# When two engines split the weight pieces: order around three stage boundaries of a two-block transformer kernel

## Chip, cores and metric

The kernel runs on one core of a Trainium2 chip. The metric is the device time of one execution in microseconds (us). A profiled execution gives the rows below; it has a time of its own, which is set beside those of the unprofiled runs.

## What is computed

Two blocks of two layers each, on 512 tokens of width 1024, all in float32. The first block, per layer: half of a gated FFN, an attention (stick-breaking in layer 0, a sliding window of 128 in layer 1), half of a second FFN.

```
for i in range(DEPTH):
    x = x + 0.5 * swiglu(rms_norm(x, norm_gains[i, 0]), ffn_w_gate_up[i, 0], ffn_w_down[i, 0])
    h = rms_norm(x, norm_gains[i, 1])
    x = x + (stick_breaking_attention | sliding_window_attention)(h, ...)   # ends in "o @ w_out"
    x = x + 0.5 * swiglu(rms_norm(x, norm_gains[i, 2]), ffn_w_gate_up[i, 1], ffn_w_down[i, 1])
```

The second block adds two gated mixers (differential attention, windowed attention) over the same x and 256 context tokens, with shifts and scales from a modulation product, and a last norm. The change touches nothing of the second block.

## The kernel before

**Layout.** Everything is transposed: x lies as eight tiles of 128 features by 512 tokens. A weight piece is 128 x 1024 float32: the eight 128 x 128 blocks that make one output tile of 128 features (L439 to L441 multiply them with the eight input tiles).

**Three passes.** To keep float32 accuracy each operand is split in a rounded high part and a low rest. `split_hi` (L427, ScalarE, the copy at L430) makes wh from raw, `split_lo` (L432, VectorE, L434) makes wl = raw - wh. `three_pass` issues low x high (L439), high x low (L440), high x high (L441), so a piece is 24 matmuls of 512 columns.

**The ring.** There are four slots for split pieces (wh, wl) and two for raw ones. `load` (L413 to L425, on SP's queue) waits until the piece two before has been split, `split_hi` waits for the landing and for `product` of the piece four before in its slot, `project` (L443) waits for `lo_done` and raises `product` with its last matmul. Pieces are numbered through a stage: `half(st, t)` is piece t of stage st; where t runs past the last one it names the first pieces of the next stage.

**Norm.** A norm that precedes an FFN or an attention of the first block is "late": the matmuls run on x times the gain, and the result is multiplied by 1/rms, which is made meanwhile: `square` (ScalarE, L474), `add_square` (VectorE, a copy at L486 for tile 0 and a sum at L488 for the others), `mean` (TensorE, L734, a matmul with a constant matrix that waits for the eighth sum), `root` (ScalarE: a table load, logarithm L1418, exponential L1420, a table load).

**The start.** `first_norm` on ScalarE (L1383) splits piece 0, makes the high parts of the scaled input (L1387) with the split of piece 1 after the fourth, then all eight squares, then the copy of the mask constants (L1394). VectorE has the matching low parts and sums (L2025). The first FFN's `two(0, ...)` (L1477, L2156) begins with the splits of pieces 2 and 3; then comes `root`, then silu of the gate tile and the split of piece 4. TensorE (`ffn`, L748) does half of piece 0, half of piece 1, the rest of 0, the mean, the rest of 1, then 2, 3 and a loop over the other pieces. In the first FFN VectorE also works off modulation products, whose rows POOL's queue loads.

**Stick-breaking and its output projection.** `pair(i)` handles two heads. In the last one, pair 7, TensorE does seven eighths of the projection's pieces 0 and 1, the running sums (L835, L839), four eighths of piece 2, the product with the values for the first head, three eighths more, and the product for the second head. ScalarE and VectorE split piece 2 of the projection at the end of pair 7, after the last `weights` (exponential L1538 and high part L1541; low part L2267).

**`out_projection`.** For each of eight tiles n, ScalarE: the split of a piece ahead, `gained_hi` (scaled input for the next norm, L1408), `square`; VectorE: the low part of that split, `gained_lo` and `add_square` of tile n - 1 (L2061, L488), then `residual` (L2114), which waits for product n and adds the tile to x. The residual of tile n also frees the accumulation bank that TensorE uses for tile n + 4. Both engines execute in order. In the projection after the sliding window there are also a square and a sum of a context tile per step (L494, L501). `st.ahead` (L191) says how many pieces had been split before the stage: 3 after stick-breaking, 4 after the sliding window, 2 in the two others. The condition at L1977 and L2736 starts the splits in the stage with piece n + 2 at step n, as soon as n + 2 is at least `st.ahead`.

Of the kernel before, what the change touches and what calls it, by code (L numbers as in the profile page):

```python
# [153 lines left out]
def make_plan():  # L154
    plan = Plan()

    def norm(gain, **kw):
        late = kw.pop("late", False)
        plan.stage("norm", gain=gain, count=("norm",) if late else ("norm", "xf"), **kw)
        plan.stages[-1].late = late  # L160
        if late and plan.stages[-2].kind in ("ffn", "out"):
            plan.stages[-2].tail = plan.stages[-1]

    def ffn(layer, j):
        norm(24 * layer + 16 * j, late=True)
        plan.stage("ffn", lead=2 * FT + FT, layer=layer, j=j, count=("ffn", "res"))

    plan.stage("setup", count=("res",))
    ffn(0, 0)
    norm(8, late=True)  # L170
    plan.stage("sb", fixed=3, times=8)
    plan.stage("out", lead=8, w="sb", count=("res",))
    ffn(0, 1)
    ffn(1, 0)
    norm(24 + 8, late=True)
    plan.stage("sw", lead=2, fixed=2, times=4)
    plan.stage("out", lead=8, w="sw", count=("res", "cres"))
    ffn(1, 1)
    norm(48, mod=True, layer=0, who="c")
    norm(48, mod=True, layer=0)  # L180
    plan.stage("diff", fixed=4, times=8)
    plan.stage("out", lead=8, w="o0", gated=True, layer=0, ctx=True, count=("res", "cres"))
    norm(56, mod=True, layer=1, who="c")
    norm(56, mod=True, layer=1)
    plan.stage("band", lead=4, fixed=4, times=4)
    plan.stage("out", lead=8, w="o1", gated=True, layer=1, count=("res",))
    norm(64, who="final")
    plan.stage("end")
    for st in plan.stages:
        if st.kind == "out":  # L190
            st.ahead, st.done, st.banks = {"sb": (3, (7, 7, 7, 0), (7, 6, 2, 3)), "sw": (4, (7, 7, 7, 7), (6, 1, 2, 3)),  # L191
                                           "o0": (2, (0, 0, 0, 0), (0, 1, 2, 3)),
                                           "o1": (2, (0, 0, 0, 0), (0, 1, 2, 3))}[st.w]
    return plan

def build_program(nc, a, y_out):
# [27 lines left out]
    with ExitStack() as ctx:  # L224
# [497 lines left out]
        def _(pe):  # L722
# [25 lines left out]
            def ffn(st):  # L748
                f, m = st.n["ffn"], st.before["norm"] - 1

                def bank_free(t):
                    if f:
                        pe.wait_ge(xup_done, START + 8 * (st.before["res"] - 1) + 5 + t)

                bank_free(0)
                if f:
                    project(pe, *half(st, 0), ps[:, 0, :], act_h, act_l, norm=m)
                else:
                    project(pe, *half(st, 0), ps[:, 0, :], act_h, act_l, ks=range(0, 4), norm=m)
                bank_free(1)  # L760
                project(pe, *half(st, 1), ps[:, 1, :], act_h, act_l, ks=range(0, 4))
                if f == 0:
                    project(pe, *half(st, 0), ps[:, 0, :], act_h, act_l, ks=range(4, 8), norm=m)
                pe.wait_ge(const_in, 16 * 2)
                mean(st.norm, 4)
                project(pe, *half(st, 1), ps[:, 1, :], act_h, act_l, ks=range(4, 8))
                for t in (2, 3):
                    bank_free(t)
                    project(pe, *half(st, t), ps[:, t, :], act_h, act_l)
                with pe.Fori(1, FT // 2) as i:  # L770
                    for t in range(4):
                        slot, n = half(st, t, i)
                        pe.wait_ge((gr_done, ur_done)[t % 2], START + i * 2 + (FT * f + t // 2 - 1))
                        project(pe, slot, n, ps[:, t, :], act_h, act_l)

                def down(t, it, ks, first=False, final=False):

                    slots = [half(st, 2 * FT + t + u, it) for u in range(2)]
                    for slot, n in slots:
                        pe.wait_ge(lo_done[slot], START + n + 1)  # L780
                    for n in range(KT):
                        if first and n == 4:
                            pe.wait_ge(ur_done, START + FT * (f + 1))
                        for u in range(2):
                            last = three_pass(pe, ps[:, (4 + n) % 8, :], wtile(wl, slots[u][0], n),
                                              wtile(wh, slots[u][0], n), h_l[:, ks[u], :], h_h[:, ks[u], :],
                                              first and u == 0, final and u == 1)
                            if n == KT - 1:
                                last.then_inc(product[slots[u][0]], 1)
                        if final and n < KT - 1:  # L790
                            last.then_inc(down_done, 1)

                pe.wait_ge(hlo_done, START + FT * f + FT - 2)
                down(0, 0, (0, 1), first=True)
                pe.wait_ge(hlo_done, START + FT * (f + 1))
                with pe.Fori(0, 4) as i:
                    down(2, i, (i * 4 + 2, i * 4 + 3))
                    down(4, i, (i * 4 + 4, i * 4 + 5))
                down(18, 0, (18, 19))
                down(20, 0, (20, 21), final=True)  # L800
# [574 lines left out]
        def _(act):  # L1375
# [7 lines left out]
            def first_norm(st):  # L1383
                split_hi(act, *half(st.following, 0))
                for k in range(KT):
                    act.wait_ge(x_in[k], 16)
                    act.activation(act_h[:, k, :], x[:, k, :], ACT.Identity,  # L1387
                                   scale=vec[:, st.gain + k:st.gain + k + 1]).then_inc(xhi_done, 1)
                    if k == 3:
                        split_hi(act, *half(st.following, 1))  # L1390
                for n in range(KT):
                    square(act, stages[0], n)
                act.wait_ge(const_in, 16 * 2)
                act.activation(kr[:, :, :].rearrange("p a b -> p (a b)"), krows, ACT.Copy).then_inc(consts_done, 1)  # L1394
# [70 lines left out]
            def ffn(st):  # L1465
                f = st.n["ffn"]
# [8 lines left out]
                    act.activation(h_h[:, i * 2 + u, :], tmp[:, 2 + u, :], ACT.Copy).then_inc(hhi_done, 1)  # L1475

                def two(i, first):  # L1477
                    split_hi(act, *half(st, 2, i))
                    split_hi(act, *half(st, 3, i))
                    if first:  # L1480
                        root(st.norm)
                    silu(0, i)
                    split_hi(act, *half(st, 4, i))
                    h_hi(0, i)
                    split_hi(act, *half(st, 5, i))
                    silu(1, i)
                    h_hi(1, i)
# [21 lines left out]
            def stick_breaking(st):  # L1509
# [33 lines left out]
                def pair(i, nxt):  # L1543
# [4 lines left out]
                    if nxt:  # L1548
                        q_hi(i + 1)
                        split_hi(act, *loop_half(st, 2, i + 1))  # L1550
                        k_hi(i + 1)
                    weights(i, 0)
                    weights(i, 1)
                    if nxt:
# [1 line left out]
                        v_hi(i + 1)  # L1556
                        split_hi(act, *loop_half(st, 1, i + 2))
                    else:
                        split_hi(act, *half(st.following, 2))
                    act.wait_ge(B.pv, START + i + 1)  # L1560
                    act.activation(o_h[:, i, :], ps[:, 6 if nxt else 0, :], ACT.Copy).then_inc(B.oh, 1)

# [411 lines left out]

            def out_projection(st):
                for n in range(KT):
                    if n + 2 >= st.ahead and (n < 6 or more(st)):  # L1977
                        split_hi(act, *half(st, n + 2))
                    if st.tail:
                        gained_hi(st.tail, n)  # L1980
                    square(act, st, n)
# [26 lines left out]
        def _(dve):  # L2008
# [16 lines left out]
            def first_norm(st):  # L2025
                split_lo(dve, *half(st.following, 0))
                for k in range(KT):
# [2 lines left out]
                    gained_lo(st, k)  # L2030
                    if k == 3:
                        split_lo(dve, *half(st.following, 1))
                for n in range(KT):
                    add_square(dve, stages[0], n)
                dve.wait_ge(consts_done, 2)
# [81 lines left out]
            def ffn(st):  # L2117
# [35 lines left out]
                                                        1.0, 0.0, ALU.mult, ALU.add, mpart[:, f, n, v:v + 1])  # L2153
                    last.then_inc(mod_used, 1)

                def two(i, extra):  # L2156
                    split_lo(dve, *half(st, 2, i))
                    split_lo(dve, *half(st, 3, i))
                    gate_scaled(0, i)
                    up_scaled(0, i)  # L2160
                    if extra:
# [13 lines left out]

                if f < 2:
                    for i in range(FT // 2):
                        two(i, i > 0)
                else:
                    with dve.Fori(0, FT // 2) as i:  # L2180
                        two(i, False)
# [35 lines left out]
            def stick_breaking(st):  # L2217
# [52 lines left out]
                def pair(i, nxt):  # L2270
# [6 lines left out]
                    if nxt:  # L2277
# [2 lines left out]
                        split_lo(dve, *loop_half(st, 2, i + 1))  # L2280
                        k_scaled(i + 1)
                        k_lo(i + 1)
                    weights(i, 0)
                    if nxt:
                        v_scaled(i + 1)
# [3 lines left out]
                        v_lo(i + 1)  # L2289
                        split_lo(dve, *loop_half(st, 1, i + 2))  # L2290
                    else:
                        split_lo(dve, *half(st.following, 2))
                    dve.wait_ge(B.oh, START + i + 1)
                    dve.tensor_tensor(o_l[:, i, :], ps[:, 6 if nxt else 0, :], f32(o_h[:, i, :]),
                                      ALU.subtract).then_inc(B.ol, 1)
# [435 lines left out]
            def out_projection(st):  # L2731
# [1 line left out]
                    dve.wait_ge(ctx_in, 16)  # L2733
                    dve.nop().then_inc(cup_done, KT)
                for n in range(KT):
                    if n + 2 >= st.ahead and (n < 6 or more(st)):  # L2736
                        split_lo(dve, *half(st, n + 2))
                    if n:
                        if st.tail:
                            gained_lo(st.tail, n - 1)  # L2740
# [105 lines left out]
```

## Time and profile before

| | us |
|---|---|
| median of 3 runs | 2899.4 (2897.13 to 2899.71) |
| the profiled execution | 2898.55 |
| its span | 2896.8 |
| TensorE busy | 2774.8 (96%) |
| VectorE busy | 1630.3 (56%) |
| ScalarE busy | 1137.9 (39%) |
| POOL busy | 156.0 (5%) |

The span is what lies between the first and the last instruction of the program; 1.75 us of the profiled execution lie outside it. TensorE's busy time covers nearly all of the span, but it counts matmuls at their modelled length, slow ones as long ones. The chain of work that ended last lies on TensorE for 86%, on VectorE for 6% and on ScalarE for 5% of the span.

### The profile page before, as it was taken

How to read it: one execution, taken by the hardware profiler on the slowest of the kernel's cores; microseconds unless marked ns; L12 is line 12 of the kernel's file. 1: busy time of each engine (PE TensorE's matmuls, PEld its weight loads, DVE VectorE, ACT ScalarE, POOL GpSimd, SP SyncE). 2: the span in 40 equal slices, each digit the busy share in tenths (PEclk: the TensorE clock that was granted, in tenths of full speed). 3: DMA queues.
4: the chain of work that ended last, by engine and by line, in shares of the span. 5: the costliest groups of instructions: out<-in, count | busy, mean ns of one | idle time of the engine just before them, and what ended most of it. 6: DMA issues, size and time to landing. Idle time of an engine off the chain costs nothing.

```text
span 2896.8 us, 38373 instructions
## 1 busy us (share of the span) xinstructions
PE 2774.8 (96%) x14094; PEld 2294.8 (79%) x14094; DVE 1630.3 (56%) x2512; ACT 1137.9 (39%) x1782; POOL 156.0 (5%) x192
## 2 busy tenths in 40 slices
PE   8999999989999999999997999999999996999997
PEld 6888888878888888888776788887888885878776
DVE  5665466655665454432685544415666666467774
ACT  4232156544332143321463422214455555245443
POOL 0000000000000000000110000000010010010100
PEclk9999999999999999999998999999999997999998
DMA  5444421213444433332211333321111110211112
GB/s 170 135 129 145 133 70 48 61 44 109 135 130 141 145 102 95 94 100 96 67 37 31 94 101 94 96 99 55 48 37 36 43 36 15 59 44 30 45 30 66
DMA packets 329771, 235.27 MB, mean 81 GB/s; under 512 B 8080, under 2 KB 309264, under 8 KB 329552
## 3 DMA queue, kind: packets, MB, share of 16 engines
q1 hardware_dynamic: 321168, 205.50, 23.9%
q0 software_dynamic: 8512, 28.58, 3.4%
q8 instruction: 54, 0.88, 0.1%
q14 instruction: 37, 0.30, 0.0%
HBM read 231.96 MB, written 2.10 MB: 81 GB/s over the span
## 4 chain that ended last, share of the span: by engine, by line
PE 86%; DVE 6%; ACT 5%; issue 2%; DMA 0%; POOL 0%; SPq 0%; ACTq 0%; DVEq 0%; POOLq 0%
PE ps L439 24%; PE ps L441 24%; PE ps L440 24%; PE ps L728 2%; PE ps L1087 2%; PE ps L1224 2%; PE ps L1062 1%; DVE tmp L488 1%; ACT apr L1870 1%; DVE act_l L2061 1%; PE ps L963 1%; PE ps L835 1%; DVE x L2114 1%; ACT wh L430 1%; PE ps L839 1%
## 5 line engine op out<-in xcount | busy, mean ns | idle before, releaser
L439 PE MATMUL ps<-act_h,wl 128*128 128x512 f32 x2224 | 893.3, 402 | 14.5 <-DVE act_l L2061 13.2
L441 PE MATMUL ps<-act_h,wh 128*128 128x512 f32 x2224 | 869.4, 391 | 0.0
L440 PE MATMUL ps<-act_l,wh 128*128 128x512 f32 x2224 | 868.8, 391 | 0.0
L434 DVE TENSOR_TENSOR wl<-raw,wh 128x1024 fp32r<-128x1024 f32 x382 | 462.7, 1227 | 392.0 <-ACT wh L430 389.2
L430 ACT ACTIVATE wh<-raw 128x1024 fp32r<-128x1024 f32 x382 | 392.9, 1051 | 428.3 <-PE ps L441 343.9
L439 PEld LDWEIGHTS ps<-act_h,wl 128*128 128x128 f32 x2224 | 419.4, 189 | 108.2 <-DVE wl L434 8.9
L440 PEld LDWEIGHTS ps<-act_l,wh 128*128 128x128 f32 x2224 | 419.9, 189 | 90.3 <-issue 8.0
L441 PEld LDWEIGHTS ps<-act_h,wh 128*128 128x128 f32 x2224 | 419.1, 188 | 89.6
L439 PE MATMUL ps<-h_h,wl 128*128 (+1 forms) x704 | 278.4, 396 | 0.0
L440 PE MATMUL ps<-h_l,wh 128*128 (+1 forms) x704 | 278.4, 396 | 0.0
L441 PE MATMUL ps<-h_h,wh 128*128 (+1 forms) x704 | 278.4, 396 | 0.0
L2131 DVE TENSOR_TENSOR tmp<-ps,tmp 128x512 f32<-128x512 f32 x88 | 60.9, 692 | 325.8 <-PE ps L441 325.8
L1475 ACT ACTIVATE h_h<-tmp 128x512 f32 (+1 forms) x88 | 55.6, 632 | 387.8 <-DVE tmp L2137 387.6
L440 PEld LDWEIGHTS ps<-h_l,wh 128*128 128x128 f32 x704 | 132.3, 188 | 32.0
L439 PEld LDWEIGHTS ps<-h_h,wl 128*128 128x128 f32 x704 | 132.3, 188 | 32.0
L441 PEld LDWEIGHTS ps<-h_h,wh 128*128 128x128 f32 x704 | 132.3, 188 | 31.9
L1470 ACT ACTIVATE tmp<-tmp 128x512 f32<-128x512 f32 x88 | 55.7, 633 | 188.8 <-DVE tmp L2125 188.8
L439 PE MATMUL ps<-actc_h,wl 128*128 128x256 f32 x352 | 106.7, 303 | 4.6 <-DVE actc_l L2084 4.6
L440 PE MATMUL ps<-actc_l,wh 128*128 128x256 f32 x352 | 101.5, 288 | 0.0
L441 PE MATMUL ps<-actc_h,wh 128*128 128x256 f32 x352 | 101.2, 287 | 0.0
L2125 DVE TENSOR_TENSOR tmp<-ps,tmp 128x512 f32<-128x512 f32 x88 | 60.6, 688 | 59.9 <-PE ps L441 50.5
L2142 DVE TENSOR_TENSOR h_l<-tmp,h_h 128x512 fp32r<-128x512 f32 (+1 forms) x88 | 60.6, 688 | 40.4 <-ACT h_h L1475 40.4
(316 smaller groups left out, 3844.2 us busy)
## 6 DMA issues: line engine op xcount, KB each, us to landing
raw<-in_ffn_w_gate_up SPq DMA_DIRECT2D x176, 512.0 KB, 4.1
raw<-in_ffn_w_down SPq DMA_DIRECT2D x88, 512.0 KB, 3.7
raw<-in_a_w_in SPq DMA_DIRECT2D x32, 512.0 KB, 4.0
wmod<-in_w_mod POOLq DMA_DIRECT2D x48, 256.0 KB, 3.3
xc<-in_w_mod POOLq DMA_DIRECT2D x48, 256.0 KB, 3.4
raw<-in_sb_w_in SPq DMA_DIRECT2D x24, 512.0 KB, 4.0
raw<-in_b_w_in SPq DMA_DIRECT2D x20, 512.0 KB, 4.0
raw<-in_w_o SPq DMA_DIRECT2D x16, 512.0 KB, 3.8
```

Of the source, the lines that this page charges most:

```text
L430: act.activation(wh[:, slot, :], raw[:, slot % RAWS, :], ACT.Copy).then_inc(hi_done[slot], 1)
L434: dve.tensor_tensor(wl[:, slot, :], raw[:, slot % RAWS, :], f32(wh[:, slot, :]), ALU.subtract).then_inc(lo_done[slot], 1)
L439: pe.matmul(bank, w_lo, r_hi, start=start, stop=False, skip_group_check=skip)
L440: pe.matmul(bank, w_hi, r_lo, start=False, stop=False, skip_group_check=skip)
L441: return pe.matmul(bank, w_hi, r_hi, start=False, stop=stop, skip_group_check=skip)
L728: last = pe.transpose(psf[:, bank * SEQ + b * P:bank * SEQ + (b + 1) * P], src(b), fconst(F_IDENT))
L1087: last = pe.matmul(ps[:, 7, c0:c0 + count * P], a_[:, c // 4, tile, v_of(e)], b_[:, e, s_, first * P:(first + count) * P], start=s_ == 0 a ...
L1224: last = pe.matmul(psf[:, KEYS * e + c0:KEYS * e + c1], a_[r, q], b_[r, c0:c1], start=n == 0, stop=n == 2, skip_group_check=True)
L1470: act.activation(tmp[:, u, :], tmp[:, u, :], ACT.Silu).then_inc(sil_done, 1)
L2125: dve.tensor_tensor(tmp[:, u, :], ps[:, 2 * u, :], tmp[:, 5, :], ALU.mult).then_inc(gr_done, 1)
L2131: dve.tensor_tensor(tmp[:, 2 + u, :], ps[:, 2 * u + 1, :], tmp[:, 5, :], ALU.mult).then_inc(ur_done, 1)
L2142: dve.tensor_tensor(h_l[:, i * 2 + u, :], tmp[:, 2 + u, :], f32(h_h[:, i * 2 + u, :]), ALU.subtract).then_inc(hlo_done, 1)
```

## The change

It has four parts. (1) In the first FFN the splits of pieces 2 and 3 move from `two(0)` into `first_norm`, ahead of the squares on ScalarE and of the sums on VectorE; TensorE's mean moves from between the halves of piece 1 to behind piece 2, and its wait for the constants stands there. In the other FFNs the mean stays where it is and that wait is gone. (2) In pair 7 of stick-breaking the split of the projection's piece 2 moves ahead of the last exponentials, and piece 3 is split where piece 2 was. (3) `st.ahead` of that projection is 4 instead of 3. (4) In every output projection step n now splits piece n + `st.ahead` as long as it is below 10 (8 in the last one). After stick-breaking that is pieces 4 to 9 at steps 0 to 5 (before: 3 to 9 at steps 1 to 7); after the sliding window pieces 4 to 9 at steps 0 to 5 (before: at steps 2 to 7). In the two projections with 2 ahead nothing changes.

```diff
@@ make_plan
-            st.ahead, st.done, st.banks = {"sb": (3, (7, 7, 7, 0), (7, 6, 2, 3)), "sw": (4, (7, 7, 7, 7), (6, 1, 2, 3)),
+            st.ahead, st.done, st.banks = {"sb": (4, (7, 7, 7, 0), (7, 6, 2, 3)), "sw": (4, (7, 7, 7, 7), (6, 1, 2, 3)),
@@ TensorE, ffn
                 if f == 0:
                     project(pe, *half(st, 0), ps[:, 0, :], act_h, act_l, ks=range(4, 8), norm=m)
-                pe.wait_ge(const_in, 16 * 2)
-                mean(st.norm, 4)
+                else:
+                    mean(st.norm, 4)
                 project(pe, *half(st, 1), ps[:, 1, :], act_h, act_l, ks=range(4, 8))
                 for t in (2, 3):
                     bank_free(t)
                     project(pe, *half(st, t), ps[:, t, :], act_h, act_l)
+                    if f == 0 and t == 2:
+                        pe.wait_ge(const_in, 16 * 2)
+                        mean(st.norm, 4)
@@ ScalarE, first_norm
                     if k == 3:
                         split_hi(act, *half(st.following, 1))
+                split_hi(act, *half(st.following, 2))
+                split_hi(act, *half(st.following, 3))
                 for n in range(KT):
                     square(act, stages[0], n)
@@ ScalarE, ffn
                 def two(i, first):
-                    split_hi(act, *half(st, 2, i))
-                    split_hi(act, *half(st, 3, i))
+                    if f or not first:
+                        split_hi(act, *half(st, 2, i))
+                        split_hi(act, *half(st, 3, i))
@@ ScalarE, stick_breaking, pair
                         k_hi(i + 1)
+                    else:
+                        split_hi(act, *half(st.following, 2))
                     weights(i, 0)
                     weights(i, 1)
...
                     else:
-                        split_hi(act, *half(st.following, 2))
+                        split_hi(act, *half(st.following, 3))
@@ ScalarE, out_projection
-                    if n + 2 >= st.ahead and (n < 6 or more(st)):
-                        split_hi(act, *half(st, n + 2))
+                    if n + st.ahead < (10 if more(st) else 8):
+                        split_hi(act, *half(st, n + st.ahead))
```

VectorE has the same edits with `split_lo`, at the places that answer to these.

## Rows read from the trace of the kernel before

**Rows 1.** The page: span and number of instructions.
```profile
span 2896.8 us, 38373 instructions
```

**Rows 2.** TensorE's waits, whole span: us in total, times, longest us.
```profile
PE ps L439 <- DVE act_l L2061: 13.2, 4, 8.9
...
PE ps L439 <- DVE wl L434: 8.2, 2, 5.2
...
PE ps L439 <- DVE sb_o_l L2294: 1.5, 1, 1.5
```

**Rows 3.** TensorE by stretch: length, busy (matmuls), granted clock, DMA share, GB/s.
```profile
26.00:37.50 11.50, 11.50 (x52) 1.00 0.53 155
...
628.10:633.30 5.20, 5.17 (x12) 0.50 0.35 104
639.40:643.30 3.90, 2.34 (x9) 1.00 0.00 0
646.10:651.00 4.90, 4.83 (x14) 0.65 0.38 107
651.00:680.80 29.80, 29.73 (x128) 1.00 0.36 103
1619.40:1623.30 3.90, 3.90 (x10) 0.52 0.06 18
```

**Rows 4.** Timeline of TensorE, 20 to 38 us: start, length, [idle before].
```profile
21.41 1.20 PE L734 MATMUL ps<-tmp,kf 128*128 128x512 f32 x2 [2.58 <-DVE tmp L488]
...
37.55 0.39 PE L439 MATMUL ps<-act_h,wl 128*128 128x512 f32 x1
```

**Rows 5.** DMA issues at 8.2 and at 12.8 us: size, us to landing.
```profile
raw<-in_ffn_w_gate_up SPq DMA_DIRECT2D x1, 512.0 KB, 9.6
...
raw<-in_ffn_w_gate_up SPq DMA_DIRECT2D x1, 512.0 KB, 6.8
```

**Rows 6.** Timelines of ScalarE and VectorE, 13 to 30 us.
```profile
13.79 1.14 ACT L474 ACTIVATE tmp<-x 128x512 f32<-128x512 f32 x2
...
20.30 0.83 ACT L1394 ACTIVATE kr<-tmp 128x768 fp32r<-128x768 f32 x1
...
24.33 0.69 ACT L1418 ACTIVATE tmp<-ps,eps_t 128x512 f32<-128x512 f32 x1
...
26.99 0.63 ACT L1470 ACTIVATE tmp<-tmp 128x512 f32<-128x512 f32 x1
...
15.25 0.42 DVE L486 COPY tmp<-tmp 128x512 f32<-128x512 f32 x1
...
28.78 1.22 DVE L434 TENSOR_TENSOR wl<-raw,wh 128x1024 fp32r<-128x1024 f32 x1 [0.42 <-ACT wh L430]
```

**Rows 7.** Timelines at the end of stick-breaking, ScalarE, VectorE and TensorE.
```profile
615.64 1.27 ACT L1534 ACTIVATE sw_h<-eb 128x1280 fp32r<-128x1280 f32 x1 [0.40 <-DVE eb L2257]
...
626.81 1.22 DVE L434 TENSOR_TENSOR wl<-raw,wh 128x1024 fp32r<-128x1024 f32 x1
...
628.13 0.77 PE L439 MATMUL ps<-sb_o_h,wl 128*128 128x512 f32 x1 [5.34 <-issue]
```

**Rows 8.** Timelines of VectorE and ScalarE in the projection after stick-breaking.
```profile
641.85 0.69 DVE L2114 SCALAR_TENSOR_TENSOR x<-ps,x 128x512 f32<-128x512 f32 x1 [1.12 <-PE ps L441]
...
643.73 1.04 ACT L430 ACTIVATE wh<-raw 128x1024 fp32r<-128x1024 f32 x1
...
654.16 1.04 ACT L430 ACTIVATE wh<-raw 128x1024 fp32r<-128x1024 f32 x1
...
680.52 0.75 DVE L2061 SCALAR_TENSOR_TENSOR act_l<-x,columns,act_h 128x512 fp32r<-128x512 f32 x1 [0.79 <-ACT act_h L1408]
```

**Rows 9.** The same in the projection after the sliding window.
```profile
1578.48 0.69 DVE L2114 SCALAR_TENSOR_TENSOR x<-ps,x 128x512 f32<-128x512 f32 x1 [2.23 <-PE ps L441]
...
1583.34 1.04 ACT L430 ACTIVATE wh<-raw 128x1024 fp32r<-128x1024 f32 x1
...
1618.59 0.75 DVE L2061 SCALAR_TENSOR_TENSOR act_l<-x,columns,act_h 128x512 fp32r<-128x512 f32 x1 [0.79 <-ACT act_h L1408]
```

More of the change, by code:

```diff
@@ L2032, in first_norm @@
                         split_lo(dve, *half(st.following, 1))
+                split_lo(dve, *half(st.following, 2))
+                split_lo(dve, *half(st.following, 3))
                 for n in range(KT):
@@ L2154, in modulated, with two @@
                     last.then_inc(mod_used, 1)
-                def two(i, extra):
-                    split_lo(dve, *half(st, 2, i))
-                    split_lo(dve, *half(st, 3, i))
+                def two(i, extra, split=True):
+                    if split:
+                        split_lo(dve, *half(st, 2, i))
+                        split_lo(dve, *half(st, 3, i))
                     gate_scaled(0, i)
@@ L2177, in ffn @@
                     for i in range(FT // 2):
-                        two(i, i > 0)
+                        two(i, i > 0, f > 0 or i > 0)
                 else:
@@ L2282, in pair @@
                         k_lo(i + 1)
+                    else:
+                        split_lo(dve, *half(st.following, 2))
                     weights(i, 0)
@@ L2291, in pair @@
                     else:
-                        split_lo(dve, *half(st.following, 2))
+                        split_lo(dve, *half(st.following, 3))
                     dve.wait_ge(B.oh, START + i + 1)
@@ L2735, in out_projection @@
                 for n in range(KT):
-                    if n + 2 >= st.ahead and (n < 6 or more(st)):
-                        split_lo(dve, *half(st, n + 2))
+                    if n + st.ahead < (10 if more(st) else 8):
+                        split_lo(dve, *half(st, n + st.ahead))
                     if n:
```

## Prediction

> **What bounds the kernel now.** I read the page first: TensorE is busy 96% of a span of 2896.8 us [rows 1], so time is gained only where TensorE stands idle or runs at its low clock. Then the waits of TensorE alone: few are long, and they name the vector engine's last input part (L2061, 13.2 us in 4) and a split weight piece (L434, 8.2 us in 2) [rows 2]. The third reading is the timeline at the three places that the diff touches: the start, the end of stick-breaking with its output projection, and the output projection after the sliding window. The reader is to see in each which work the waiting matmul follows, and what that work follows in its turn. A fourth view, busy time by stretch with the granted clock, prices the slow matmuls behind a gap [rows 3].
>
> **Two paces.** In the first FFN some 51 matmuls of 512 columns fill 26.0 to 37.5: 0.227 us each, 5.45 a piece [rows 3]. In the output projection 128 fill 29.8 us: 0.233 each, 5.6 a piece [rows 3]. At the low clock (0.50 granted, 1.2 of 2.4 GHz) twelve take 5.2 us, 0.433 each: 0.2 us lost per matmul [rows 3]. The gap of 5.34 us went straight into that level; a stretch that follows idle time of 2.9 us shows 0.65, one after two gaps in the sliding stage 0.52. After the 1.5 us before 640.9 the clock stayed at 1.00 [rows 2, 3]. So a gap of 2 us or more costs about nine slow matmuls more, 1.8 us; one of 1.5 or less nothing.
>
> **Part 1, the start.** Before, TensorE did pieces 0 and half of 1 by 18.8, then idled 2.58 us for the sum of squares, ran the mean at 21.41 and nine or so matmuls at the low clock; piece 4 began at 37.55 [rows 4]. The mean now goes behind piece 2, so the other half of piece 1 and piece 2 (36 matmuls, 8.2 us) run without a gap to 27.0, if piece 2 is split by 21.5. It lands at 8.2 + 9.6 = 17.8 and piece 3 at 12.8 + 6.8 = 19.6 [rows 5], long after ScalarE is free at 13.8 [rows 6]. Here is the price: ScalarE's queue is in order, so eight squares, and the mask copy behind them, wait for both landings. Splits of 1.05 us each run at 17.8 and 19.6; the squares begin at 20.6, and VectorE's first copy, at 15.25 before, waits for the low split of piece 3 until 21.9: 6.6 us later [rows 6]. The sum, ready for 21.41 before, is ready at about 28.0. Piece 2 is split by 20.2, in time. TensorE therefore idles 1.0 us at 27.0, starts the mean at 28.0, and piece 3 ends 6.0 us later (0.53 of issue and 24 matmuls) at 34.0. Next in line is the root: logarithm at about 29.05 instead of 24.33 (the mask copy ends at 27.7, a table load is done by 29.0), and then the same chain as before. From the logarithm to the low split of piece 4 it took 30.0 - 24.33 = 5.7 us [rows 6], so piece 4 is ready at 34.75: 0.75 us of idle time. Piece 4 begins at 34.8 instead of 37.55: **gain 2.75 us**. Both gaps are short, so no low clock; if they cause it all the same, 1.8 less. The landing time is the sensitive term: each us by which piece 3 lands later is a us of gain lost. The removed wait for the constants in the other FFNs was already met; I take it at nothing (bounds 0 and 0.1 us each, far below the rows). SP's queue issues the same loads in the same order; those of pieces 4 and 5 go out earlier, since the splits that free their buffers are earlier. POOL's loads wait for things that do not move.
>
> **Part 2, the end of stick-breaking.** TensorE's 5.34 us before 628.13 is named "issue", but the instruction waits for the low split of piece 2, which is done at 626.81 + 1.22 = 628.03 [rows 7]. The split now stands ahead of the last exponentials. The high part of the second softplus ends at 616.9 [rows 7]; the split follows until 618.0, and VectorE, which still has a low part to make, is done at about 619.7 (an estimate from the 1.22 for 1024 columns). TensorE wants it at 628.13 - 5.34 = 622.8. The piece was loaded long ago, as its buffer came free with piece 0's split at 603. Both engines wait for TensorE's running sums there, so the inserted 1.0 and 1.2 us are hidden. The first twelve matmuls go at 0.233 instead of 0.433. Gain at this point: 5.34 + 2.4 = 7.7 us. All up to the first residual (641.85 before [rows 8]) moves by that: the product of piece 0 is done at 634.1.
>
> **Part 3, its output projection.** Before, piece 3 was split only at 643.73 [rows 8], and TensorE idled 3.0 us (the other of the two waits for a split piece [rows 2]) and then ran slow. Now it is split by 628. But TensorE is not alone here: ScalarE and VectorE run one chain through all eight tiles (split, residual, scaled input, square, sum), one step of 5.35 us with a split in it: from 643.73 to 654.16 are two of them, the first 0.27 shorter by a copy in place of a sum [rows 8]. The next FFN's first piece needs the last low part, done at 680.52 + 0.75 = 681.27, though TensorE had been through the other seven eighths 0.6 us before. So this chain sets the end. Before it had seven splits and took 39.4 us from 641.85. Now it has six, from the product at 634.1: 4.1 us for step 0 (its residual stands behind a split), 5.1 for step 1, 3 x 5.35 to the start of step 5 at 659.35. A step without a split is 5.35 less 1.07 and 1.14 for the two halves, and less some 0.4 as the low part then runs beside the square: 2.75. From the last split (643.73 + 5.08 + 5 x 5.35 = 675.56) to the end was 5.7 us before. The end: 659.35 + 5.7 + 2 x 2.75 = 670.6. Against 681.3 that is 10.7 us, Part 2's 7.7 included. TensorE needs 5.6 x 5 + 4.9 = 32.9 us from 635.5 to the same point, 668.4: it will idle some 2.0 to 2.2 us there, which is new, and by the rows above that costs 1.8 us at the low clock. **Gain 8.9 us** (10.7 if the clock holds). The new waits are for a product by the split of the piece four later; behind each are queued the scaled input and square on ScalarE and the residual on VectorE. Product n comes 3 to 8 us before the engines reach step n, so only step 0 waits. Piece 4's load can go at 620 and lands long before 634.
>
> **Part 4, after the sliding window.** The 5.2 us for a split piece [rows 2] will vanish, but the same kind of chain sets the end: first residual 1578.48, six splits from 1583.34 on, 5.99 us a step (one of six rows), last low part done at 1619.34 [rows 9]. The six splits remain and only stand earlier: 4.4 + 5.6 + 3 x 6.0 + 6.0 + 2 x 3.1 = 40.2 us from 1578.5 gives 1618.7. **Gain 0.7 us**; the idle time moves to the next FFN's first piece, in portions of 2 us for single eighths. The low clock follows there already (0.52 [rows 3]); more slow matmuls could cost 0 to 2 us.
>
> The Trainium skill (TensorE: Matmul & The Clock Gate, What's actually happening) says that the number of slow matmuls at a start varies from run to run, 6, 11 or 14. By that each drop would cost 1.2 to 2.8 us, an estimate from its counts at this trace's 0.2 us, in place of 1.8.
>
> **The sum.** 2.75 + 8.9 + 0.7 = 12.3 us. The profiled execution took 2898.55, 1.75 more than its span; it gives 2886.2. The median of the runs shown is 0.85 above it: **2887 us**.
>
> **Rivals.**
> (a) The clock holds at the end of the projection, as it did after 1.5 us: 14.1 us, 2885. For it: the gap of 2.0 to 2.2 lies between 1.5 and the 2.2 that did fall. Against: it is nearer to the latter. 0.2.
> (b) The start gives nothing back: piece 3 lands a little later, both short gaps grow to 2 us and bring the low clock, 1.8 us once or twice. The start is then worth 0 and the sum is 9.5, 2890. For it: transfers there take 6.8 to 9.6 us [rows 5]. Against: no load ahead of them moves. 0.15.
> (c) The edit does not do what it says at the end of stick-breaking: piece 2 is split early, but the next thing late (exponentials or their low part) holds TensorE for as long. Then 7.7 and part of the projection go, and 3 to 5 us are left, no measurable change: 2895. Against: TensorE has 2.8 us of matmuls of piece 2 before it needs those weights. 0.07.
> (d) Slower: the split waits for product n, ahead of the residual that frees the accumulation bank. If the ring closed, each of twelve splits would add its 2.2 us to TensorE's path: 26 us less the 12 won, 2901. It decides only when product n comes later than ScalarE reaches step n; the margin of 3 us or more speaks against it. 0.04.
>
> **How the numbers follow.** Forecast 0.54, (a) 0.2, (b) 0.15, (c) 0.07, (d) 0.04. The range holds the forecast with its clock terms, (a) and (b): 2883 to 2893.5. A measurement of this kernel tells about 0.2%, 5.8 us, from no change: faster 0.88, same 0.08, slower 0.04.
>
> **What would show it.** At the start: a mean near 28.0 with about 1.0 us idle before it, and piece 4 near 34.8. At the end of stick-breaking: no gap at 622.8 (less the start's gain). In the projection: no gap before piece 3, then one of about 2 us before the last eighth of the next FFN's first piece. After the sliding window: the 5.2 us gone and three or four gaps of 2 us in their stead, the end 0.7 earlier. I am wrong if piece 3 lands late, if a step without a split is not 2.75, or if the low clock comes at other places.

## The result and the profile after

Seven runs of each kernel on the same chip: 2898.6 us before (2897.13 to 2899.71), **2887.47 us** after (2887.13 to 2889.27), ratio 0.9964 with a 95% interval of 0.9952 to 0.9975. That is 11.1 us less, 0.4%; the forecast was 2887. The profiled execution of the changed kernel has a span of 2885.6 us.

The page of the changed kernel, first lines:

```profile
span 2885.6 us, 38370 instructions
...
PE 2774.9 (96%) x14094; PEld 2294.2 (80%) x14094; DVE 1630.5 (57%) x2512; ACT 1139.1 (39%) x1782; POOL 156.3 (5%) x192
```

Span less TensorE's busy time is its idle time: 122.0 us before, 110.7 after. The whole difference of the two profiles, 11.2 us, is idle time (11.3). TensorE's busy time, which counts slow matmuls at their length, did not fall at all (2774.8 to 2774.9), though the stretches of low clock at the three gaps that the change removes (behind the 2.58, 5.34 and 3.0 us) are gone. Others came in their place, as the part on the prediction shows.

TensorE's waits of the changed kernel, whole span (answers to [rows 2]):

```profile
PE ps L439 <- DVE act_l L2071: 17.3, 7, 8.6
...
PE ps L439 <- DVE sb_o_l L2307: 1.5, 1, 1.5
...
PE ps L439 <- DVE x L2124: 1.0, 1, 1.0
```

No wait for a split weight piece (L434) is left. The waits for the scaled input's low part (now L2071) have grown from four to seven, 13.2 to 17.3 us (8.9 and 8.6 of them is the wait for the very first matmul): part of the idle time moved there.

**The start.** The changed kernel's timelines, TensorE (answers to [rows 4]):

```profile
8.60 0.77 PE L439 MATMUL ps<-act_h,wl 128*128 128x512 f32 x1 [8.60 <-DVE act_l L2071]
...
14.89 0.40 PE L439 MATMUL ps<-act_h,wl 128*128 128x512 f32 x1
...
27.84 1.02 PE L734 MATMUL ps<-tmp,kf 128*128 128x512 f32 x2
...
34.46 0.50 PE L439 MATMUL ps<-act_h,wl 128*128 128x512 f32 x1
```

and ScalarE and VectorE (answers to [rows 6]):

```profile
17.23 1.06 ACT L430 ACTIVATE wh<-raw 128x1024 fp32r<-128x1024 f32 x1 [2.94 <-DMA raw<-in_ffn_w_gate_up]
19.19 1.06 ACT L430 ACTIVATE wh<-raw 128x1024 fp32r<-128x1024 f32 x1 [0.90 <-DMA raw<-in_ffn_w_gate_up]
20.15 1.14 ACT L474 ACTIVATE tmp<-x 128x512 f32<-128x512 f32 x2
...
21.42 0.42 DVE L486 COPY tmp<-tmp 128x512 f32<-128x512 f32 x1
21.96 5.47 DVE L488 TENSOR_TENSOR tmp<-tmp 128x512 f32<-128x512 f32 x7
...
33.18 1.23 DVE L434 TENSOR_TENSOR wl<-raw,wh 128x1024 fp32r<-128x1024 f32 x1 [0.26 <-ACT wh L430]
```

Both splits end waits for a DMA, and the squares start 6.4 us later than before. The sum is done at 27.4. TensorE reaches the mean at 27.8, without a gap, because it came 0.8 us later than forecast: 14 of its first matmuls ran slow against 7 before, until 14.9 (the length falls from 0.63 to 0.40 there). Piece 4 is split at 34.4 and begins at 34.46, 0.1 us after piece 3: 3.1 us earlier than before.

**The end of stick-breaking and its projection**, ScalarE and VectorE of the changed kernel (answers to [rows 7] and [rows 8]):

```profile
613.90 1.04 ACT L430 ACTIVATE wh<-raw 128x1024 fp32r<-128x1024 f32 x1
...
631.13 1.06 ACT L430 ACTIVATE wh<-raw 128x1024 fp32r<-128x1024 f32 x1 [1.90 <-PE ps L441]
635.24 1.04 ACT L430 ACTIVATE wh<-raw 128x1024 fp32r<-128x1024 f32 x1
640.32 1.04 ACT L430 ACTIVATE wh<-raw 128x1024 fp32r<-128x1024 f32 x1
645.67 1.04 ACT L430 ACTIVATE wh<-raw 128x1024 fp32r<-128x1024 f32 x1
...
659.87 0.68 DVE L2124 SCALAR_TENSOR_TENSOR x<-ps,x 128x512 f32<-128x512 f32 x1
...
662.61 0.68 DVE L2124 SCALAR_TENSOR_TENSOR x<-ps,x 128x512 f32<-128x512 f32 x1
...
666.83 0.75 DVE L2071 SCALAR_TENSOR_TENSOR act_l<-x,columns,act_h 128x512 fp32r<-128x512 f32 x1 [0.79 <-ACT act_h L1413]
```

Steps of 4.1, 5.1 and 5.35 us with a split, 2.74 without one (662.61 - 659.87), and from the first split to the end of the last low part 36.5 us. TensorE's stretches of the changed kernel (columns as in [rows 3]), and its matmul at the last eighth of the next FFN's first piece:

```profile
619.70:628.60 8.90, 8.90 (x47) 1.00 0.24 69
...
667.60:671.40 3.80, 3.76 (x16) 1.00 0.08 21
```

```profile
667.64 0.50 PE L439 MATMUL ps<-act_h,wl 128*128 128x512 f32 x1 [1.78 <-DVE act_l L2071]
```

The gap of 5.34 us and its slow matmuls are gone, and so are the 3.0 us before piece 3 and theirs. In front of the last eighth of the next FFN's first piece TensorE idles 1.78 us, and the clock stays at 1.00 behind it.

**After the sliding window**, TensorE's timeline of the changed kernel:

```profile
1570.47 0.50 PE L439 MATMUL ps<-sw_o_h,wl 128*128 128x512 f32 x1 [0.97 <-DVE x L2124]
...
1598.51 0.50 PE L439 MATMUL ps<-act_h,wl 128*128 128x512 f32 x1 [1.46 <-DVE act_l L2071]
...
1601.59 0.65 PE L439 MATMUL ps<-act_h,wl 128*128 128x512 f32 x1 [2.11 <-DVE act_l L2071]
...
1604.67 0.80 PE L439 MATMUL ps<-act_h,wl 128*128 128x512 f32 x1 [1.58 <-DVE act_l L2071]
...
1607.75 0.80 PE L439 MATMUL ps<-act_h,wl 128*128 128x512 f32 x1 [1.43 <-DVE act_l L2071]
```

Before there were a gap of 5.2 us and two of 2.25 and 1.43 us at the last eighths; now there are five of 1.0 to 2.1 us, with single eighths between the last four.

### The profile page after: what moved, and what is told of

Same layout as the page of the kernel before. It is cut to its first block, busy times and chain, and to the rows that moved or that the text cites. A ratio compares the mean times of both kernels' runs of the same rounds, so it can differ in the third digit from the quotient of the medians.

```text
span 2885.6 us, 38370 instructions
## 1 busy us (share of the span) xinstructions
PE 2774.9 (96%) x14094; PEld 2294.2 (80%) x14094; DVE 1630.5 (57%) x2512; ACT 1139.1 (39%) x1782; POOL 156.3 (5%) x192
## 4 chain that ended last, share of the span: by engine, by line
PE 86%; DVE 6%; ACT 5%; issue 2%; DMA 0%; ACTq 0%; POOL 0%; DVEq 0%; SPq 0%; POOLq 0%
PE ps L439 24%; PE ps L441 24%; PE ps L440 24%; PE ps L728 2%; PE ps L1090 2%; PE ps L1227 2%; PE ps L1065 1%; ACT apr L1878 1%; PE ps L838 1%; DVE x L2124 1%; DVE act_l L2071 1%; DVE tmp L488 1%; PE ps L966 1%; ACT wh L430 1%; DVE wl L434 1%
## 5 line engine op out<-in xcount | busy, mean ns | idle before, releaser
L439 PE MATMUL ps<-act_h,wl 128*128 128x512 f32 x2224 | 894.2, 402 | 18.8 <-DVE act_l L2071 17.3
L434 DVE TENSOR_TENSOR wl<-raw,wh 128x1024 fp32r<-128x1024 f32 x382 | 463.1, 1228 | 392.4 <-ACT wh L430 389.6
```

The costliest lines, as they stand in the source:

```text
L434: dve.tensor_tensor(wl[:, slot, :], raw[:, slot % RAWS, :], f32(wh[:, slot, :]), ALU.subtract).then_inc(lo_done[slot], 1)
L439: pe.matmul(bank, w_lo, r_hi, start=start, stop=False, skip_group_check=skip)
```

## The experiments

All times beside those of the kernel before on the same chip; idle is the span of the profiled execution less TensorE's busy time, so both columns on the right come from one execution each, and the medians from several.

| kernel | median, us | before, us | ratio (95%) | idle, us | busy, us |
|---|---|---|---|---|---|
| before | | 2898.6 | | 122.0 | 2774.8 |
| changed | 2887.5 | 2898.6 | 0.9964 (0.9952 to 0.9975) | 110.7 | 2774.9 |
| start alone | 2896.7 | 2898.4 | 0.9995 (0.9986 to 1.0004) | 118.2 | 2776.2 |
| mean's place alone | 2898.5 | 2898.2 | 0.9999 (0.9990 to 1.0008) | 119.1 | 2777.7 |
| early splits at the start alone | 2906.8 | 2898.2 | 1.0028 (1.0017 to 1.0038) | 127.7 | 2778.5 |
| stick-breaking's parts alone | 2890.7 | 2898.4 | 0.9973 (0.9963 to 0.9982) | 114.2 | 2774.3 |
| the same, splits at the old steps | 2890.7 | 2898.4 | 0.9973 (0.9962 to 0.9984) | 115.4 | 2772.2 |
| piece 2 early alone | 2890.0 | 2898.7 | 0.9970 (0.9959 to 0.9980) | 117.8 | 2776.6 |
| after the window alone | 2898.5 | 2898.4 | 1.0001 (0.9992 to 1.0010) | 120.6 | 2776.3 |
| changed, once more (one run) | 2884.2 | 2898.7 | | 110.2 | 2772.2 |
| changed, residual first | 2867.1 | 2898.2 | 0.9894 (0.9878 to 0.9909) | 102.1 | 2761.1 |
| before, residual first | 2888.2 | 2898.2 | 0.9963 (0.9949 to 0.9977) | 113.5 | 2772.9 |
| the first of these, squares first | 2869.6 | 2898.7 | 0.9896 (0.9881 to 0.9911) | 102.0 | 2766.3 |

**1. The start alone.** The changed kernel with all other edits undone.

> Only the start of the change (early splits of pieces 2 and 3, mean behind piece 2). Theory: 3 us faster than before, of which the trace should show piece 4 beginning at 34 to 35 instead of 37.55, the mean near 28, with 0 to 1 us idle before it. Rival, that the start is a wash because the squares come 6.6 us later: within 1 us of before, with a gap of 2 us or more in front of piece 4.

Measured: 1.7 us less, which the interval does not tell from nothing, between the 3 us expected and the 1 us of the rival. In the trace piece 3 is done 3.3 us earlier than before (34.37 against 37.71) and no wait for the mean or for piece 4 is left, so the rival's gap of 2 us is not there. The mechanism is as forecast; the size in the timed runs is shown no better than between 4 us less and 1 us more.

**2. Its two halves.** First the mean's place without the early splits.

```diff
-                pe.wait_ge(const_in, 16 * 2)
-                mean(st.norm, 4)
+                else:
+                    mean(st.norm, 4)
...
                     project(pe, *half(st, t), ps[:, t, :], act_h, act_l)
+                    if f == 0 and t == 2:
+                        pe.wait_ge(const_in, 16 * 2)
+                        mean(st.norm, 4)
```

> Of the start only the mean's place behind piece 2; pieces 2 and 3 are split behind the squares as before. Theory: TensorE then waits up to 1.9 us for piece 2 (split by 23.4) and piece 4 begins near 35.8: 1 to 2 us faster than before, 1 us or so less than with both edits. Rival, the early splits are the whole gain: no difference from before.

Measured: 0.3 us more, no change; the expected 1 to 2 us are not there in the timed runs. In the trace they are, up to piece 4: it begins at 36.06, 1.5 us earlier than before, and the span is the same all the same, as TensorE's busy time is 2.9 us longer. TensorE's gap in front of piece 2 is only 0.31 us, since it arrives there late itself (its first matmul at 9.6 and 14 matmuls at the low clock, 7 before, cost 2.0 us against the trace of before by the end of the first piece). Then the early splits without the mean's new place.

```diff
 first_norm (ScalarE; VectorE alike)
+                split_hi(act, *half(st.following, 2))
+                split_hi(act, *half(st.following, 3))
                 for n in range(KT):
                     square(act, stages[0], n)
 ffn, two(i, first)
+                    if f or not first:
                     split_hi(act, *half(st, 2, i))
                     split_hi(act, *half(st, 3, i))
```

> Of the start only the early splits, the mean between the halves of piece 1 as before. Theory: pieces 2 and 3 land at 17.8 and 19.6, the squares wait for both, the sum is ready near 27.9 and TensorE idles for 8 us in front of the mean: 6.5 us slower than before. Rival, the landing does not hold the squares: no slower than before.

The mean in this kernel:

```profile
28.10 2.04 PE L734 MATMUL ps<-tmp,kf 128*128 128x512 f32 x2 [8.05 <-DVE tmp L488]
```

An idle time of 8.05 us, as expected, and 8.6 us slower in the timed runs (6.5 expected). So the price named in the forecast is real: the early splits hold the squares back by more than 6 us, and only the mean's new place makes them free. Of the two edits neither gains anything in the timed runs by itself.

**3. Stick-breaking's parts alone**: start and sliding window as before.

> Only the end of stick-breaking and its projection (early split of piece 2, four ahead, splits at steps 0 to 5); the projection after the sliding window as before. Theory: 10.8 us less at the start of the last eighth of the next FFN's first piece, 9 to 11 us in the total, as the low clock falls or not in a gap of about 2 us there and at later gaps. Rival, that the three parts only work together: clearly less than 9.

Measured: 7.7 us less in the timed runs, below the expected 9 to 11, so by its number the rival was met. The trace speaks against it: the end of the attention comes 9.05 us earlier and the last eighth of the FFN's first piece 11.96; 1.2 of both are won at the start of that execution by its own clock, and the rest, 7.9 and 10.8, is what these parts give in the changed kernel too. The parts alone (1.7 and 7.7, and nothing after the window) make 9.4 of the 11.1 us, a difference that the intervals do not tell from none. Behind the last eighth the low clock takes some back: it falls at the gap of 1.78 us,

```profile
669.40:673.20 3.80, 3.80 (x10) 0.56 0.09 27
```

where in the changed kernel, behind a gap of the same length, it held (16 matmuls in the same 3.8 us).

**4. The same with splits at the old steps** (piece n + 2 at steps 2 to 7; the cut is shown against the changed kernel):

```diff
-                    if n + st.ahead < (10 if more(st) else 8):
-                        split_hi(act, *half(st, n + st.ahead))
+                    if n + 2 >= st.ahead and (n < 6 or more(st)):
+                        split_hi(act, *half(st, n + 2))
```

> As the run with stick-breaking's parts alone, but in the projection piece n + 2 is split at steps 2 to 7, as before. Theory: what counts is that one split of seven has left the chain and that piece 2 is early, not at which steps the six others stand: within 0.7 us of the run with the new rule (10.3 against 10.7 at the last eighth). Rival, the steps matter: 2 us or more slower than that run.

Measured: 2890.7 both, and in the two traces the last eighth begins at 669.37 and 669.39. The steps at which the six splits stand do not matter here.

**5. Piece 2 early alone.**

```diff
 pair (ScalarE; VectorE alike)
                         k_hi(i + 1)
+                    else:
+                        split_hi(act, *half(st.following, 2))
                     weights(i, 0)
...
-                    else:
-                        split_hi(act, *half(st.following, 2))
```

> The kernel before with one edit: the projection's piece 2 is split ahead of the last exponentials of stick-breaking; piece 3 stays at step 1. Theory: TensorE's gap of 5.3 us and the twelve slow matmuls behind it go, 7.7 us at the end of the attention, and the gap of 3.0 us before piece 3 stays; the chain of seven splits starts 7.7 us earlier and is as long as before, so 5 to 8 us in the total, 2 to 3 less than with piece 3 early too. Rival, the exponentials that now stand behind the split hold TensorE: 3 us or less.

Measured: 8.7 us less, slightly more than expected. The waits of this kernel between 600 and 700 us:

```profile
PE ps L439 <- DVE wl L434: 3.0, 1, 3.0
PE ps L439 <- DVE act_l L2061: 1.8, 1, 1.8
PE ps L439 <- DVE sb_o_l L2294: 1.5, 1, 1.5
```

The 5.3 us are gone, the 3.0 us before piece 3 stayed, as expected. Behind those 3.0 us the clock did not fall, where in the kernel before it did ([rows 3], 646.1, granted 0.65):

```profile
639.30:644.30 5.00, 4.96 (x21) 1.00 0.36 105
```

But that this kernel is as fast as the one with piece 3 early too was not expected: the traces differ by 3.6 us of idle time (117.8 against 114.2, of which 1.0 lies at the start), the medians not at all. The traced execution is no typical one here: it took 2896.2 us, 6 more than the median of the eight. Why the second part of stick-breaking's gain does not show in time is left open.

**6. After the sliding window alone.**

> Only the projection after the sliding window splits from step 0 on. Theory, the chain on ScalarE and VectorE sets its end: TensorE's wait of 5.2 us vanishes, three or four gaps of 1.4 to 2.2 us come in its place, total 0 to 1 us faster. Rival, TensorE's wait for piece 4 was the cost: 5 us faster.

Measured: no difference. TensorE's waits in this kernel, 1575 to 1625 us:

```profile
PE ps L439 <- DVE act_l L2062: 6.5, 4, 2.1
PE ps L439 <- DVE x L2115: 1.0, 1, 1.0
```

The wait of 5.2 us for a split piece has been replaced by five waits of 7.5 us in all, against 8.9 before. TensorE was not waiting for piece 4 as such, but for a chain that was about as long as before.

**7. The residual first.** If split, residual, scaled input, square and sum form one chain, then an edit that breaks it is to let VectorE do residual n, which waits for the same product as the split, ahead of the split's low part.

```diff
                 for n in range(KT):
+                    if st.tail:
+                        residual(st, n, st.banks[n % 4], mod[:, st.layer, 16 + n, 0:1] if st.gated else 1.0, *half(st, n))
                     if n + st.ahead < (10 if more(st) else 8):
                         split_lo(dve, *half(st, n + st.ahead))
...
-                    residual(st, n, st.banks[n % 4], mod[:, st.layer, 16 + n, 0:1] if st.gated else 1.0, *half(st, n))
+                    if not st.tail:
+                        residual(st, n, st.banks[n % 4], mod[:, st.layer, 16 + n, 0:1] if st.gated else 1.0, *half(st, n))
```

> The changed kernel, and on VectorE the residual of tile n ahead of the low split of piece n + 4 in the two projections that feed an FFN. Theory, one chain over both engines (split, residual, scaled input, square, sum) sets the end of both: with the residual out of it TensorE's gaps in the next FFN's first piece vanish, 2.2 us after stick-breaking and 7.9 us plus the slow matmuls around them after the sliding window, 10 to 13 us less than the changed kernel, about 2876. Rival, the split itself or VectorE's load sets the end: 3 us or less.

Measured: 2867.1 us, 31 less than before and 20 less than the changed kernel. TensorE's waits between 600 and 1620 us in this kernel:

```profile
PE ps L439 <- DVE sb_o_l L2307: 1.5, 1, 1.5
...
PE ps L439 <- DVE wl L434: 0.5, 1, 0.5
```

No wait for the scaled input is left in either projection; piece 4's split costs 0.5 us once. Against the changed kernel's trace the product of the FFN's first piece comes 2.6 us earlier after stick-breaking, and the stretch from piece 4 to the mean after the sliding window is 12.1 us shorter. Together that is 14.7 us, a little above the expected 10 to 13, and it confirms the chain. The 20 us are more, and the expected 2876 missed by 9: idle time fell by 8.6 us in the trace and busy time by 13.8, and of the busy time 2.7 us fell in the sliding window stage and 4.6 in the second block, which the edit does not touch. What lies outside the two stretches is 7.7 us in this trace, and only 2.6 in that of experiment 8, which has the same edit. Why the low clock came less often there is not shown.

The same edit on the kernel before:

> The kernel before with the same one edit, its splits where they were. Theory: the chain is gone here too, so 8 to 11 us less than before, nearly all after the sliding window; TensorE's gaps of 5.3 us at the end of stick-breaking and of 3.0 us before piece 3 stay, and a gap of some 2.5 us before piece 4 stays after the sliding window, as piece 4 is split two steps later. Rival, the edit needs the earlier splits: 3 us or less.

Measured: 10.0 us less. Its waits between 600 and 1625 us:

```profile
PE ps L439 <- DVE wl L434: 7.0, 2, 4.0
PE ps L439 <- issue: 5.3, 1, 5.3
PE ps L439 <- DVE sb_o_l L2294: 1.5, 1, 1.5
```

The gaps of 5.3 and 3.0 us stay, as expected, and the one before piece 4 is 4.0 instead of 2.5: split two steps later, it is now the late thing. With the chain broken the new split rule closes this gap (4.0 to 0.5 us, between this kernel and the one above), where with the chain whole it took 1.4 us off the waits (8.9 to 7.5). It was not timed by itself.

**8. Squares first**, on the kernel with the residual first.

```diff
 first_norm (ScalarE; VectorE alike)
-                split_hi(act, *half(st.following, 2))
-                split_hi(act, *half(st.following, 3))
                 for n in range(KT):
                     square(act, stages[0], n)
+                    if n == 4:
+                        split_hi(act, *half(st.following, 2))
+                split_hi(act, *half(st.following, 3))
```

> The kernel with the residual first, and at the start five squares ahead of the split of piece 2, three more ahead of that of piece 3, so that they fill the wait for the landings. Theory: the sum is ready near 22 instead of 28, and since TensorE reaches the mean only at 28 nothing moves: within 1 us of the kernel with the residual first, the small gap in front of piece 4 stays or closes. Rival, the late squares cost time through the root and the splits behind it: 2 us or more faster than that kernel.

VectorE in this kernel:

```profile
19.41 1.23 DVE L434 TENSOR_TENSOR wl<-raw,wh 128x1024 fp32r<-128x1024 f32 x1
20.56 2.27 DVE L488 TENSOR_TENSOR tmp<-tmp 128x512 f32<-128x512 f32 x3
```

The sum is done at 22.8 instead of 27.4, and piece 4 begins at 34.50 as in the changed kernel. The median is 2.4 us above that of the kernel with the residual first, within the spread of the two (four runs each, 2865 to 2871), so the expected 1 us can't be told, but the rival's 2 us faster is not there. By the trace the squares' delay of 6.4 us costs nothing where the mean stands behind piece 2.

**9. The changed kernel once more.**

> The changed kernel once more, unchanged. Theory, the low clock behind a gap of about 2 us depends on the moment and not on the kernel: gaps and busy times the same to 0.1 us, but the low clock may begin at others of them (behind the 1.8 us after stick-breaking, or not behind the 1.85 us at the start of the sliding window), and the first slow matmuls differ in number. Rival, the kernel fixes it: the same stretches of low clock as in its first profile.

Its first lines:

```profile
span 2882.4 us, 38370 instructions
...
PE 2772.2 (96%) x14094; PEld 2289.5 (79%) x14094; DVE 1630.0 (57%) x2512; ACT 1138.4 (39%) x1782; POOL 156.0 (5%) x192
```

The same kernel, 3.2 us shorter, with idle times that differ by 0.5 us; the rest is busy time. Of the two gaps that the expectation named, the clock held behind the 1.78 us and fell behind the 1.85 us in both executions; up to 1520 us this is the rival's outcome, but for the number of matmuls at 1.2 GHz at the start, 14 and 12. Later, behind the gap of 2.4 us near 1538, it began at once in one execution and 2.2 us later in the other.

## Why the prediction was right, and where it was not

**Where the time goes.** The total (12.3 forecast, 11.1 measured) and the sign are right. Most terms of idle time are nearly exact, the clock terms are not. One figure of the forecast was added up wrong: rival (d) loses 26 us less 12, which is 14 us more than 2899, 2913 and not 2901. Nothing else hangs on it.

**Part 1.** Forecast: landings at 17.8 and 19.6, sum at 28.0, gaps of 1.0 and 0.75 us, piece 4 at 34.8. Measured: 17.2 and 19.2, sum at 27.4, gaps of 0 and 0.1, piece 4 at 34.46. The two gaps missed because TensorE reached the mean 0.8 us later than forecast (more slow matmuls at its start) and the sum came 0.6 earlier; 3.1 us in the trace against 2.75, and only 1.7 in the timed runs of the start alone. That the squares would be late, and that the mean's place pays for it, is shown by experiment 2.

**Part 2.** 7.7 forecast at the end of the attention; 7.87 in the trace (10.78 there less 2.91 before it). The moved splits are hidden, as forecast.

**Part 3.** The chain from the first product to the last low part: 36.5 us forecast and measured, a step without a split 2.75 forecast and 2.74 measured, the last eighth 10.7 us earlier forecast and 10.8 measured, TensorE's idle time there 2.0 to 2.2 forecast and 0.38 + 1.78 measured (0.6 before). **Missed:** the 1.8 us for the low clock behind it. In the changed kernel the clock held, which is rival (a), though not with rival (a)'s 2885 us. In the kernels of experiments 3 and 5 it fell behind the same gap.

**Part 4.** 0.7 forecast, 0.6 in the trace (11.65 at the last eighth less 11.04 at the first product), and nothing in the timed runs of this part alone. The gaps in portions came as forecast, four of 1.4 to 2.1 us in place of three or four of 2, and one of 1.0 us in the projection.

**The step that failed** is the term of the low clock, in two ways. First its rule, that a gap of 2 us or more costs about nine slow matmuls more. The slow matmuls behind the gaps that the change removes did go, but the length of a gap does not settle what follows it: the gap forecast at 2.0 to 2.2 us came with 1.78, and behind those the clock held in some kernels and fell in others; it fell behind 1.85 us in the changed kernel and held behind 2.96 us in experiment 5. Second, the sum had terms only for the places that the change touches, as if the clock stayed as it was everywhere else. TensorE's stretches from the start to the same matmul, a few us in front of the sliding window stage's gap of 1.85 us, before and after:

```profile
0.00:1411.08 1411.08, 1387.59 (x6359) 1.00 0.37 109
```

```profile
0.00:1397.37 1397.37, 1383.51 (x6360) 1.00 0.37 110
```

There TensorE has been busy 4.1 us less, and the changed kernel is 13.7 us ahead. At the end its busy time is the same, 2774.9: of the 4.1 us, 1.6 came back at the start of the sliding window stage and 1.1 towards its end, the others in its output projection and in the second block. The granted clock at the first of these places, behind the same gap of 1.85 us; before,

```profile
1423.60:1429.00 5.40, 5.37 (x21) 1.00 0.00 0
```

and in the changed kernel:

```profile
1409.90:1415.30 5.40, 5.40 (x17) 0.68 0.00 0
```

So the right total is partly luck: 1.8 us charged that did not come, against about 3 us lost at places that the forecast did not look at. What decides in which of two kernels the clock falls behind the same gap stays open. Rivals (c) and (d) are out: no gap came back at 622.8, and product n was always early enough. Rival (b) did not occur: piece 3 landed at 19.2, not later than the 19.6 of the forecast. That the squares hang on this landing is real (experiment 2).

## What to carry to other kernels

When two in-order engines share a per-tile routine, write down the chain through both queues, one step's length with and without each optional instruction, and compare it with the consumer's pace. Moving an instruction along such a chain gave nothing (experiments 4 and 6); taking one out of it gave its length (36.5 us with six splits, 39.4 with seven); and putting the instruction that others wait for ahead of the one that only prepares the future gave most: 14.7 us in the two stretches that it touches and 20 in the timed runs, against 11 for the whole change. Before a split is moved ahead of other work, look up when its data lands: the queue behind it waits for that too.

## What the runs showed of the hardware

The low clock behind a gap is not a function of the gap alone. In thirteen traces the gap of 1.85 us at the start of the sliding window stage (1.85 to 1.88) was followed by 1.2 GHz in nine (the changed kernel's 0.68 above) and not in four; the gap of 1.78 us after stick-breaking in two of five; the 1.50 us at the end of the attention in none of thirteen. Nor was a longer gap always followed by it: not the 2.96 us of experiment 5 nor 2.11 us in front of the mean in experiment 4, where the clock stayed at 1.00. One kernel run twice differed by 2.7 us of TensorE's busy time with the same gaps. At the start of a kernel 7 to 14 matmuls ran slow. The Trainium skill (TensorE: Matmul & The Clock Gate, What's actually happening) says that this number varies from run to run, with the phase of the clock's control when the kernel starts; these traces agree, with 14 and 12 in the two executions of the changed kernel. An edit of a few microseconds is therefore better judged by idle time in the trace than by the total alone.

A weight piece of 512 KB took 9.6 and 6.8 us to land in the crowded start [rows 5], 9.2 in the changed kernel:

```profile
raw<-in_ffn_w_gate_up SPq DMA_DIRECT2D x1, 512.0 KB, 9.2
```
